# A matrix-vector product spread over four column groups of the tensor array

### What is the reference?

```python
silu_c = jax.nn.silu(c)[:, None, :]
silu_cx = jax.nn.silu(c_ctx)
for i in range(DEPTH):                      # DEPTH = 2, D_MODEL = 1024
    mod  = jnp.split(silu_c  @ w_mod[i] + b_mod[i], 6, axis=-1)   # w_mod[i]: 1024 x 6144
    modx = jnp.split(silu_cx @ w_mod[i] + b_mod[i], 6, axis=-1)
    h = _rmsnorm(x, g_pre_mix[i]) * (1.0 + mod[1]) + mod[0]
    ...
    x = x + mod[2] * _rmsnorm(y, g_post_mix[i])
    h = _rmsnorm(x, g_pre_ffn[i]) * (1.0 + mod[4]) + mod[3]
    ...
    x = x + mod[5] * _rmsnorm(f, g_post_ffn[i])
```

### What was edited?

The conditioning vectors are padded with zeros to 32 columns. Of the eight products of a chunk, number `kt` writes rows `32 * (kt % 4)` to `32 * (kt % 4) + 31` of the bank, so that each of four column groups of the array accumulates two products. All 128 rows of the bank are copied to `MROW`. In place of the transposes, a product of each 128x128 piece of `MROW` with a 0/1 matrix of two columns both transposes and adds the four partial sums.

```diff
-    ("cos", 256), ..., ("iota", 256), ("lower8", 64))
+    ("cos", 256), ..., ("iota", 256), ("lower8", 64), ("pick", 2))
-    ("c", 16), ("g_pre_mix", 16), ...
+    ("c", 256), ("g_pre_mix", 16), ...
-        SC_ = sb("SC", 16)
+        SC_ = sb("SC", 32 * KT)
-        SC = view(SC_, 0, KT, 2)
+        SC = view(SC_, 0, KT, 32)
...
-                        i = mm(b[0:2, :], SC[:, kt, :], weight(("mod", g), kt), kt == 0, kt == KT - 1)
+                        i = mm(b[32 * (kt % 4):32 * (kt % 4) + 32, :], SC[:, kt, :], weight(("mod", g), kt), kt < 4,
+                               kt >= KT - 4)
...
-                            i = nc.tensor.transpose(b[:, 2 * j:2 * j + 2], MROW[0:2, 128 * j:128 * j + 128],
-                                                    IDENT[0:2, 0:2])
+                            i = mm(b[:, 2 * j:2 * j + 2], MROW[:, 128 * j:128 * j + 128], const("pick"), True, True)
...
-                    drained_by(nc.scalar.activation(MROW[0:2, :], bank(("mod", g))[0:2, :], ACT.Copy), ("mod", g))
+                    drained_by(nc.scalar.activation(MROW[:], bank(("mod", g)), ACT.Copy), ("mod", g))
...
+    put("pick", i % 32 == np.arange(2)[None, :])
...
-    put("c", np.stack([by_tile(a["c_ctx"]), by_tile(a["c"][0])], 2).reshape(128, 16))
+    c = np.zeros((128, KT, 32), np.float32)
+    c[:, :, 0:2] = np.stack([by_tile(a["c_ctx"]), by_tile(a["c"][0])], 2)
+    put("c", c.reshape(128, KT * 32))
```

### Where does the old version spend its time?

The page is one execution under the profiler, slowest core; times in us unless marked ns, Lnnn a source line. Parts: engine busy times, 40 slices in busy tenths (PEclk is TensorE's granted clock), DMA queues, the critical chain, the costliest instruction groups (busy, mean ns, idle before and its releaser), DMA issues.

```text
span 2584.1 us, 26885 instructions
## 1 busy us (share of the span) xinstructions
PE 2363.0 (91%) x10416; PEld 1748.4 (68%) x10417; DVE 1399.6 (54%) x1295; ACT 1099.1 (43%) x1022; POOL 0.2 (0%) x4
## 2 busy tenths in 40 slices
PE   7998999999999989867897979998979798899996
PEld 2854464378876549535786867887868687688785
DVE  2424753432220062654786855565868687366685
ACT  2324211332220142232675744455757576354573
POOL 0000000000000000000000000000000000000000
PEclk9999989999999999888898989999989899899998
DMA  8130421422212423102596955665969698366593
GB/s 337 45 114 33 163 98 65 163 83 97 88 70 76 158 98 123 74 15 84 191 375 233 375 198 187 223 226 216 377 234 368 237 368 309 122 222 226 214 374 114
DMA packets 67809, 476.15 MB, mean 184 GB/s; under 512 B 7312, under 2 KB 8464, under 8 KB 12048
## 3 DMA queue, kind: packets, MB, share of 16 engines
q1 hardware_dynamic: 66560, 471.33, 48.3%
q10 hardware_dynamic: 1040, 2.10, 0.2%
HBM read 472.35 MB, written 1.05 MB: 183 GB/s over the span
## 4 chain that ended last, share of the span: by engine, by line
PE 46%; issue 3%; DVE 2%; ACT 2%; DVEq 0%; ACTq 0%
PE PS L544 44%; PE PS L941 1%; DVE W_LO L1842 1%; ACT W_HI L1340 0%; ACT L1375 0%; ACT AREA L1394 0%; ACT AREA L1375 0%; DVE X L1499 0%; DVE H L1494 0%; DVE AREA L1876 0%; DVE AREA L1834 0%; DVE AREA L1916 0%; PE PS L1009 0%; ACT AREA L1372 0%; DVE H L1820 0%
## 5 line engine op out<-in xcount | busy, mean ns | idle before, releaser
L1842 DVE TENSOR_TENSOR W_LO<-RAW,W_HI 128x2048 fp32r<-128x2048 f32 x336 | 766.0, 2291 | 226.4 <-ACT W_HI L1340 225.6
L1340 ACT ACTIVATE W_HI<-RAW 128x2048 fp32r<-128x2048 f32 x336 | 641.2, 1915 | 262.2 <-PE PS L544 258.9
L544 PE MATMUL PS<-W_HI,XH 128*128 128x512 f32 x1120 | 451.0, 403 | 54.6 <-issue 46.3
L544 PE MATMUL PS<-W_LO,XH 128*128 128x512 f32 x1120 | 443.9, 396 | 0.0
L544 PE MATMUL PS<-W_HI,XL 128*128 128x512 f32 x896 | 355.1, 396 | 0.0
L544 PE MATMUL PS<-AREA_R 128*128 128x512 f32 (+2 forms) x896 | 320.9, 362 | 8.2 <-DVE H_R L1478 5.2
L544 PEld LDWEIGHTS PS<-W_HI,XH 128*128 128x128 f32 x1120 | 215.1, 192 | 103.0 <-issue 54.4
L544 PE MATMUL PS<-AREA 64*128 64x128 f32 (+6 forms) x1264 | 211.0, 361 | 65.3 <-issue 41.2
L1485 DVE TENSOR_TENSOR W_LO<-RAW,AREA_R 128x2048 fp32r<-128x2048 f32 (+3 forms) x51 | 108.9, 2140 | 266.7 <-ACT AREA_R L1118 266.6
L544 PE MATMUL PS<-H_R,AREA_R 128*128 128x512 f32 (+2 forms) x656 | 252.2, 384 | 0.0
L544 PEld LDWEIGHTS PS<-W_LO,XH 128*128 128x128 f32 x1120 | 215.5, 192 | 43.5
(11 more groups left out here) (198 smaller groups left out, 2180.1 us busy)
## 6 DMA issues: line engine op xcount, KB each, us to landing
RAW<-stream_dram SPq DMA_DIRECT2D x433, 1024.0 KB, 4.9
RAW<-stream_dram SPq DMA_DIRECT2D x16, 704.0 KB, 4.2
X<-x_dram ACTq DMA_DIRECT2D x1, 2048.0 KB, 29.3
CONST<-const_dram SPq DMA_DIRECT2D x1, 1632.0 KB, 12.5
RAW<-stream_dram SPq DMA_DIRECT2D x2, 768.0 KB, 7.9
out_dram<-X SPq DMA_DIRECT2D x1, 1024.0 KB, 4.5
PARAM<-param_dram SPq DMA_DIRECT2D x1, 762.5 KB, 4.3
RAW<-stream_dram SPq DMA_DIRECT2D x1, 512.0 KB, 3.8
```

Of the source, the lines that this page charges most:

```text
L544: return nc.tensor.matmul(out, lhsT, rhs, start=start, stop=stop)
L1340: nc.scalar.activation(HI[:, q % SPLITS * PIECE:(q % SPLITS + 1) * PIECE], slot(n), ACT.Copy).then_inc(sem("hi_made"), 1)
L1842: V_.tensor_tensor(LO[:, l0:l0 + PIECE], slot(n), HI[:, q % SPLITS * PIECE:(q % SPLITS + 1) * PIECE].bitcast(f32), ALU.subtract).then_inc( ...
```

### What were the times without the change?

| | before |
|---|---|
| median of 3 runs | 2585.25 us (2580.66 to 2586.41) |
| profiled execution, span | 2584.1 us |
| TensorE busy (matmul / weight load) | 2363.0 us, 91% / 1748.4 us, 68% |
| VectorE busy | 1399.6 us, 54% |
| ScalarE busy | 1099.1 us, 43% |
| modulation products (`PS<-RAW,SC`) | 384 records, 176.7 us busy |
| their transposes (`PS<-CONST,MROW`) | 96 records, 9.7 us busy |
| mean granted TensorE clock | 0.950 of full |

### Did it help?

Faster: a run takes 0.83% less time than it did.

| | before | after |
|---|---|---|
| median in the same job | 2585.83 us (4 runs) | 2564.81 us (4 runs) |
| ratio, 95% interval | | 0.9917 [0.9902, 0.9933] |
| profiled span | 2584.1 us | 2565.1 us |
| TensorE busy | 2363.0 us | 2291.8 us |
| mean granted clock | 0.950 | 0.932 |

The kernel is 21.0 us faster; the two profiled executions differ by 19.0 us. First, groups by form of TensorE over the whole span of the kernel after (stationary, moving, count, busy us and mean ns, idle before); the first two are the products and the sums of the chunks, the third answers to the earlier trace rows. (A sum is the product with the 0/1 matrix that transposes a chunk's rows and adds its four partial sums.)

A forecast was written before the change was run, and what follows sets the result against it. The tensor queue itself was taken to set the pace, except at the start, where transfers do. Terms 6 + 5 + 11 + 2 - 3 = 21 us gave 2564 us, range 2546 to 2580.

The forecast's parts named there:

- the time without overlap: Strongest way to the other side: four groups do not overlap, chunks stay at 7 us, kernel takes 2597 us; slower given 0.10.
- Overlap of the column groups: In each chunk's products, different column groups run side by side: 7.03 us becomes about 2.2 us.
- The longer sums: After each chunk, full-array products replace four transposes of 0.40 us: 1.3 us or a little more; net 3.7 us saved.
- the chunks in front of a norm's sum: Chunks 14, 15 and 19, ahead of a norm's sum: 3.6 us gained each, 11 us together.
- chunk 23: The last of the 24 chunks: 2 us gained.
- Chunks 5 to 7: Chunks after those behind the starting transfers and norm chains: perhaps 6 us gained.
- Chunks 8 to 12: Chunks alternating with gated-attention levels, VectorE already busy 16.66 of 20 us: about 5 us gained.
- Chunks that fill waits: Chunks 16 to 18 and 20 to 22 fill waits; the longer sums there cost 1 us.
- the start: Chunks 0 to 4, behind transfers and norm chains: 0 gained, less 2 us for longer sums ahead of the first norm.
- Chunk 13: Chunk that fills a state wait: 0 gained.

### Why was the prediction right, and where it was not?

**The main cause.** The kernel got 21.0 us faster (ratio 0.9917 [0.9902, 0.9933]) because products in four column groups overlap: a chunk of the modulation product takes 1.92 us at full clock instead of 7.03 us. With the rest of the change kept but all products sent to one column group, the products took 178.4 us again and the kernel 2596.31 us against 2583.51 us; the prediction had put the time without overlap at 2597 us. It got no more than 21 us faster because less than half of the chunks stand where their end releases something: with column groups for 11 of the 24 chunks alone (6 to 12, 14, 15, 19, 23, those ahead of a stage that waits for them) it took 2559.49 us, with column groups for the other 13 alone it took 2595.86 us, slower than the 2583.51 us of before.

**Overlap of the column groups: right, a little undersized.** The prediction took 2.2 us a chunk from records with a 64x64 tile, which take 0.036 us against 0.129 us with a full tile; it is 1.92 us, 7.03/1.92 = 3.7 times as fast. The ratio that it read is not all columns, as the small tile also has half the rows. A tile of 64 rows and all columns took 34.6/416 = 0.083 us before the change, so two column halves gave about 2.3 times, and that the estimate for four groups came so close is partly luck.

```profile
L544 PE MATMUL PS<-AREA 64*128 64x128 f32 x416 | 34.6, 294 | 3.1 <-DVE AREA L1644 3.1
```

The Trainium skill, page "TensorE: Matmul & The Clock Gate", Part 3 on packing small matmuls, states that outputs at different multiples of 32 partitions make matmuls run concurrently, and 2.38 times for three such tiles; this case's trace agrees on the concurrency, with four tiles and the 3.7 above.

**The longer sums: right in kind, oversized.** The sum with the 0/1 matrix that replaces four transposes of 0.40 us was put at 1.3 us or a little more; it is 1.05 us at full clock, so that a chunk with its sum saves 4.46 us and not 3.7 us. This made the terms for the chunks in front of a norm's sum too small: for chunks 14, 15 and 19 the prediction had 11 us, the traces show 5.5 + 4.6 + 4.6 = 14.7 us (chunk 14 ran partly at the lower clock before, so it saved more); for chunk 23, 2 us were predicted and 3.5 us came.

**Chunks 5 to 7, ahead of the latent attention and the gated attention: 6 us predicted, 4.3 us measured.** Chunks 6 and 7 gave 4.7 us. Chunk 5 was placed wrongly: it was 4.2 us shorter and TensorE then waited 7.29 us instead of 2.75 us for the first softmax, whose chain hangs on VectorE and ScalarE, so all was given back.

**Chunks 8 to 12, between the levels of the gated attention: right.** VectorE, busy 16.66 of 20 us, was read as the bound; 5 us were predicted for five chunks, 4.4 us came, and VectorE stands at 18.66 of 20 us afterwards. Freed there were 5 x 4.46 = 22 us.

**Chunks that fill waits: right for 16 to 18 and 20 to 22**, which stand around the later norms and in the second attention (1 us loss predicted; 1.4 and 0.5 us measured; TensorE's wait behind chunk 17 grew from 3.04 to 12.62 us).

**The clock: the step that failed.** The prediction had no term for it. Chunks that are over early leave TensorE idle (52.2 us more in all), and in some places the work behind them is then found at the lower level of the clock. The mean granted clock fell from 0.950 to 0.932; with its two levels of 1.2 and 2.4 GHz that is, by estimate, (1 - 0.950) x 2 x 2584 = 258 us at half clock before and (1 - 0.932) x 2 x 2565 = 349 us after. How much of this lies on the path is measured for one place only, the start.

The prediction had 2 us there for the longer sums; it was 4.0 us, of which 1.0 us is the length of the sums (measured with one column group, TensorE as busy as before) and 3.0 us the clock: TensorE, busy 19.3 us instead of 25.6 us between 20 and 48 us, ran the sums at 1.87 us instead of 1.05 us and the norm's sum behind them 1.1 us longer. (In this stretch the clock column of the windows reads 1.00; only the durations show the rate, so the 349 us leave it out. When the products there were repeated to keep TensorE busy, the sums took 1.05 us.)

Chunk 13, which fills a wait ahead of the gated attention's output products (the gated outputs), was predicted at 0; the kernel after lost 1.1 us there against the kernel before. The gated outputs began 2.8 us sooner, as the chunk was shorter, and took 38.4 us instead of 34.5 us, at half clock from their first products. They took 38.5 us with the short chunk 13 and unchanged levels ahead of it, and 34.5 to 36.9 us in the three kernels whose chunk 13 takes 7 us (the kernel before, the one with one column group, and the one with column groups for the 11 chunks alone). That the short chunk is the cause is not shown: chunk 13 and the gated outputs together took 42.9 to 43.8 us with a short chunk and 41.8 to 44.9 us with a long one, one trace each. What the traces do show is that the 5 us taken out of the chunk were gained at most in part.

So the total, 2564 us against 2564.81 us, is closer than its terms, and that is luck: the norms gave some 5 us more than predicted, and chunk 5, the start and the gated outputs took about as much away.

### What carries over to other kernels?

A product with few stationary columns is sped up by spreading its contraction over column groups and adding the partial sums in the transpose that has to be made anyway; here that took 7.0 us down to 1.9 us. Ask for each such product what its end releases before changing it everywhere: a filler in front of a wait gives nothing when it is shortened, and a filler that kept TensorE busy may also have kept its clock, so shortening it can make the next stage slower (3.0 us at the start here). Changing only the places on the path gave the whole gain here: 2559.49 us with 11 of 24 chunks, 2564.81 us with all.

### What did the runs show of the hardware that was not expected?

- Four column groups with all 128 rows in use and fp32 operands overlap nearly fully: 16 records, which came one every 0.43 us in one group, take 1.92 us in four, where 4 x 0.43 = 1.72 us would be the least by that spacing. In the chunk at 285.52 us four records start within 0.02 us, and the next four 0.45 us later. The 16 weight loads, 0.11 us each, hide behind them.
- A product whose result is two columns wide costs almost as much with 32 stationary rows as with 128: 0.246 us against 0.251 us a record (median), and eight of them 1.05 us in both runs. The two-row transposes took 0.197 us a record (median), half as many.
- The lower level of the clock is not only found where TensorE idles. In the gated outputs after the change TensorE was busy by its records 40.00 of 40 us (353 to 393 us) at a granted clock of 0.50.
- When such a stretch falls to half clock differs from kernel to kernel: the gated outputs were at half clock from their first products in the kernels with a chunk of 1.9 us ahead of them, and fell after 2.0, 3.4 and 5.0 us in the three with one of 7 us. The stretch took 38.4 to 38.5 us and 34.5 to 36.9 us.
